# Loading the second tile's rows among the first weights, and projecting it between the first tile's attention blocks

### What is the reference?

```python
h = rms(x, norm_w); z = h @ w_in            # 1024 -> 2304 columns: q k v gate_attn u gate_pool
q, k = rms(q), rms(k)                       # per head of 64; 8 query heads, 2 key/value heads
o = softmax over the last 128 keys, with a sink per head   # banded blocks of 128 queries
p = (trailing mean of u over 2/4/8/16 positions - u) @ w_pool * pool_scale
y = x + concat(o * silu(gate_attn), p * silu(gate_pool)) @ w_out
# the sample group does the same for one position, with cached keys, values and u
```

### Which lines change?

The weight groups come in another order, and the first of them is asked for when two rather than three of tile 0's row blocks have landed. The halo rows and the sample rows are asked for when the first weight group has landed, rather than at once. The first three row blocks of tile 1 wait for two weight groups instead of seven, seven and eight, the fourth for four instead of nine; the rows of tile 2 wait for all nine as before. `START` puts tile 1's V, K, Q0, Q1 ahead of tile 0's GP groups, and the planned times of the row blocks, the attention blocks and the pooling are new, so that the lists of all engines are in another order.

```diff
-ROWS = {0: (-0.15, 1.56), HALO: (6.52, -0.44), 1: (44.0, 1.52), SMP: (2.19, 0.08), 2: (3.39, 3.22), 3: (5.46, 9.03)}
+ROWS = {0: (0.88, 2.63), HALO: (12.65, 0.75), 1: (26.1, 4.22), SMP: (1.74, 1.73), 2: (4.69, 2.13), 3: (5.85, 9.03)}
...
-WORDER = [0, 3, 4, 5, 6, 2, 1, 8, 7]
-LANDED = [1.6, 7.9, 26.4, 27.1, 32.6, 38.9, 40.5, 42.0, 45.8]
-X1GATE = [7, 7, 8, 9]
+WORDER = [0, 3, 4, 5, 6, 1, 2, 7, 8]
+LANDED = [10.0, 13.9, 26.8, 33.0, 36.5, 41.5, 42.2, 42.9, 42.9]
+X1GATE = [2, 2, 2, 4]
...
-MISC = {"att0": 37.0, "pool0": 45.0, "snk": 14.27, "kt": 12.42, "hist": 17.02, "snu": 24.79, "spl": 29.7,
-        "spp": 30.05, "ssc": 24.33, "sgs": 0.82}
+MISC = {"att0": 42.49, "pool0": 50.2, "snk": 14.87, "kt": 6.14, "hist": 19.77, "snu": 23.18, "spl": 26.35,
+        "spp": 31.53, "ssc": 24.66, "sgs": 1.44}
...
-START = [(0, K), (0, V), (0, Q0), (0, Q0 + 1), (HALO, K), (HALO, V), (0, Q0 + 3), (0, Q0 + 2), (0, GA0 + 1),
-         (0, GA0 + 2), (0, GA0), (0, GA0 + 3), (0, U0), (HALO, U0), (0, U0 + 1), (0, U0 + 2), (0, U0 + 3), (1, V),
-         (1, K), (0, GP0 + 1), (0, GP0), (0, GP0 + 2), (0, GP0 + 3), (1, Q0), (1, U0), (1, Q0 + 1), (1, U0 + 1),
-         (1, Q0 + 2), (1, U0 + 2), (1, Q0 + 3), (1, U0 + 3), (SMP, K)]
+START = [(0, V), (0, Q0 + 1), (0, K), (HALO, K), (0, Q0), (HALO, V), (0, Q0 + 3), (0, Q0 + 2), (0, GA0), (0, GA0 + 2),
+         (0, GA0 + 3), (0, GA0 + 1), (0, U0), (0, U0 + 1), (1, V), (1, K), (HALO, U0), (1, Q0), (0, U0 + 2),
+         (0, U0 + 3), (1, Q0 + 1), (0, GP0 + 2), (0, GP0 + 1), (0, GP0), (0, GP0 + 3), (1, Q0 + 2), (1, U0 + 2),
+         (1, Q0 + 3), (1, U0 + 3), (1, U0), (1, U0 + 1), (SMP, K)]
...
-            pool.wait_ge(s_xb[2], 16)
+            pool.wait_ge(s_xb[1], 16)
...
             for n in range(4):
                 h.dma_start(out=xb[n][:], in_=x_rows(n)).then_inc(s_xb[n], 16)
+            sp.wait_ge(s_win[WORDER[0]], 16)
             h.dma_start(out=ysb[0][:], in_=x_rows(XHALO)).then_inc(s_xo[0], 16)
             h.dma_start(out=ysb[1][0:N, :], in_=x_rows(XSMP)).then_inc(s_xo[1], 16)
...
                         if n >= XFIRST[1]:
-                            sp.wait_ge(s_win[WORDER[X1GATE[min(n - XFIRST[1], 3)] - 1]], 16)
+                            gate = X1GATE[n - XFIRST[1]] if n < XSMP else len(WORDER)
+                            sp.wait_ge(s_win[WORDER[gate - 1]], 16)
```

More of the change, by code:

```diff
@@ L84 @@
-BESIDE = {1: [V, K, None, Q0, None, Q0 + 1, None, U0, None, Q0 + 2, None, U0 + 2, U0 + 3, U0 + 1, None, None, Q0 + 3,
+TOOK = {"group": 1.43, "nrm": 0.25, "pp": 0.39, "xt": 0.06, "sc": 0.31, "pv": 0.5, "small": 0.17}
+LAG = {"z": 0.25, "nrm": 0.75, "ln": 0.02, "nq": 1.55, "pp": 3.8, "pp_out": 0.02, "out": 0.02, "xh": 1.43, "xt": 3.99,
+       "xe": 0.11, "sc": 0.02, "mk": 1.36, "ea": 0.08, "el": 0.71, "eb": 2.52, "mix": 3.33}
+BLOCKS = {0: (0.38, 4.3, 2.28, 4.51), 1: (0.04, 8.32, 3.06, 6.96), 2: (1.29, 6.62, 3.49, 6.66),
+          3: (-0.11, 5.43, 2.67, 5.01)}
@@ L85 @@
+BESIDE = {1: [V, K, None, Q0, None, Q0 + 1, None, U0, None, Q0 + 2, None, U0 + 3, U0 + 2, U0 + 1, None, None, Q0 + 3,
               None],
-          2: [K, None, None, None, Q0, V, U0 + 1, Q0 + 1, None, None, U0 + 2, U0, Q0 + 2, None, Q0 + 3, U0 + 3, None,
+          2: [K, None, None, None, Q0, U0 + 1, V, Q0 + 1, U0 + 2, None, None, Q0 + 2, U0, None, Q0 + 3, U0 + 3, None,
               None],
```

### What does the profiler show before the change?

One profiled execution on the slowest core, in us unless ns is written; L12 is line 12 of the kernel. 1 busy time (PEld: TensorE's weight loads), 2 busy tenths in 40 slices (PEclk: granted clock), 3 DMA queues, 4 the chain that ended last, 5 costly groups with the idle time before them and its releaser, 6 DMA issues.

```text
span 292.9 us, 5054 instructions; the slowest of 8 cores (286.8 to 292.9 us)
## 1 busy us (share of the span) xinstructions
PE 259.2 (89%) x1623; PEld 121.4 (41%) x1623; DVE 156.7 (53%) x234; ACT 162.3 (55%) x278; POOL 84.8 (29%) x84
## 2 busy tenths in 40 slices
PE   5259796866698999999999999999999999999992
PEld 1236332333543466454455345344533444433340
DVE  1651221499755773406896985124564725277651
ACT  4624675758277895357958543227685643454410
POOL 0340000164766266100130683000056470003210
PEclk9999997979799999999999998899999999999998
DMA  6799997232607997400403024027928371057774
GB/s 166 242 143 153 168 166 238 88 123 92 217 1 98 180 217 220 77 1 2 143 18 134 0 84 144 0 66 151 203 49 216 110 192 45 0 178 200 233 211 186
DMA packets 11690, 37.76 MB, mean 129 GB/s; under 512 B 1952, under 2 KB 2496, under 8 KB 11521
## 3 DMA queue, kind: packets, MB, share of 16 engines
q1 hardware_dynamic: 8111, 29.14, 34.0%
q0 software_dynamic: 3264, 8.00, 18.0%
q10 hardware_dynamic: 290, 0.30, 0.4%
HBM read 36.76 MB, written 11.21 MB: 164 GB/s over the span
## 4 chain that ended last, share of the span: by engine, by line
PE 73%; DMA 8%; ACT 7%; issue 5%; DVE 3%; DVEq 1%; POOL 0%; SPq 0%; ACTq 0%; POOLq 0%
PE B L672 36%; PE B L741 17%; DMA xb<-xh 3%; PE BS L704 3%; PE BDEN L720 3%; PE B L667 3%; DMA win<-w_in 3%; DMA xr<-xh 2%; PE BPV L724 2%; PE B L632 2%; PE B L682 2%; ACT PT L907 2%; ACT hn L836 2%; PE B L653 1%; PE B L694 1%
## 5 line engine op out<-in xcount | busy, mean ns | idle before, releaser
L672 PE MATMUL B<-hT,win 128*128 128x512 bf16 x544 | 130.8, 390 | 2.9 <-DMA win<-w_in 2.0
L672 PEld LDWEIGHTS B<-hT,win 128*128 128x128 bf16 x544 | 53.1, 100 | 67.3 <-issue 12.8
L741 PE MATMUL B<-wout,mixT 128*128 128x512 bf16 x256 | 60.6, 379 | 0.0
L1132 POOL TENSOR_TENSOR mixT<-rden,sga 128x512 bf16<-128x512 f32 x16 | 22.9, 1432 | 120.9 <-DVE rden L1026 120.9
L1012 DVE TENSOR_TENSOR PT<-PT,cstf 128x1024 bf16<-128x1024 bf16 x32 | 27.0, 844 | 30.9 <-ACT PT L907 30.7
L907 ACT ACTIVATE PT<-BS 128x1024 bf16<-128x1024 f32 x32 | 32.7, 1022 | 16.0 <-PE BS L704 13.1
L1121 POOL TENSOR_TENSOR pta<-uT 128x527 f32<-128x527 f32 x16 | 21.2, 1322 | 58.7 <-ACT uT L870 39.3
L741 PEld LDWEIGHTS B<-wout,mixT 128*128 128x128 bf16 x256 | 23.5, 98 | 28.4 <-issue 3.6
L1035 DVE TENSOR_TENSOR ysb<-B,xr 128x512 f32<-128x512 f32 (+1 forms) x34 | 23.3, 687 | 19.8 <-PE B L741 14.0
L943 DVE SCALAR_TENSOR_TENSOR hn<-xb,st,nwb_s 128x1024 bf16<-128x1024 f32 x16 | 22.1, 1383 | 4.8 <-ACT st L842 4.0
L856 ACT ACTIVATE sq<-B 128x512 bf16<-128x512 f32 (+2 forms) x22 | 12.3, 562 | 17.6 <-PE B L672 15.3
(11 more groups left out here) (121 smaller groups left out, 272.4 us busy)
## 6 DMA issues: line engine op xcount, KB each, us to landing
xb<-xh SPq DMA_DIRECT2D x16, 512.0 KB, 7.8
xr<-xh SPq DMA_DIRECT2D x16, 512.0 KB, 6.0
y<-ysb SPq DMA_DIRECT2D x16, 512.0 KB, 4.0
win<-w_in POOLq DMA_DIRECT2D x9, 512.0 KB, 18.9
wout<-w_out POOLq DMA_DIRECT2D x8, 256.0 KB, 9.1
nks<-ck SPq DMA_DIRECT2D x3, 256.0 KB, 7.8
nvs<-cv SPq DMA_DIRECT2D x3, 256.0 KB, 7.0
ysb<-xh SPq DMA_DIRECT2D x1, 512.0 KB, 10.7
```

The costliest lines, as they stand in the source:

```text
L672: ins = h.matmul(bank[:, 0:T], win[:, j, k, :], H[:, k, 0:T], start=(k == 0), stop=(k == 7))
L741: ins = h.matmul(bank[0:rows, :], mx[:, m, b * 128:b * 128 + rows], wout[:, m, nh * 512:(nh + 1) * 512], start=(m == 0), stop=(m == 7))
L1132: h.tensor_tensor(out=mixT[t % 2][:, 0:4, b * 128:(b + 1) * 128], in0=rden[:].rearrange("p (c q) -> p c q", c=4), in1=sga[:, :, b * 128:(b ...
```

### How fast was the old version?

| | before |
|---|---|
| measured | 293.99 us (293.07 to 294.84) |
| profiled execution, its own time | 294.52 us |
| span of its slowest core | 292.9 us (cores: 286.8 to 292.9) |
| TensorE busy | 259.2 us, 89% |
| ScalarE / VectorE / GpSimd busy | 162.3 / 156.7 / 84.8 us |
| chain that ended last | TensorE 73%, DMA 8%, ScalarE 7%, issue 5% |
| DMA moved | 37.76 MB, mean 129 GB/s |

### Faster or slower?

New time over old: 0.9844, so faster.

The changed kernel takes 290.36 us (289.04 to 290.64) against 293.99 us before. The ratio is 0.9844, with a 95% interval of 0.9809 to 0.9880; the two medians by themselves give 0.9877, so the gain is between 3.6 and 4.6 us. The profiled execution took 290.18 us; its slowest core spans 288.6 us (before: 292.9), with TensorE busy for 258.4 us.

What follows compares the result with a forecast made beforehand. TensorE was taken as the limit from 100 us on, busy 49.81 of 50 us. Filled gaps (6 us) and an earlier start (1 to 2 us), less 1.5 us, net about 6: 294.0 - 6 = 288.0 us, range 282.0 to 295.0.

Steps and rivals of the forecast that it cites:

- Gaps filled: TensorE between 40 and 80 us: tile 1's early projections fill 6 of 11.7 us idle between tile 0's attention blocks.
- First projection earlier: Start of the kernel: weights started a row earlier and without the halo bring the first projection forward by 1 to 2 us.
- Weights delayed by tile 1's rows: Transfer engines, full until 50 us: 2 MB of rows ahead of gate and pooling weights cost 1.5 us.
- The way to the other side: ScalarE's ordered list: late tile 1 rows block it, attention blocks start some 5 us later, about 297 us; slower: 0.18.
- The total: Whole kernel: a net gain of about 6 us that reaches the end, 294.0 to 288 us; chance of faster 0.70.

### Why was the prediction right, and which term was wrong?

**Main cause.** The change gains because tile 1's rows arrive early enough for its projections, in their new places in the lists, to fill the gaps between tile 0's attention blocks. With this part alone (early rows, new lists, new order of the weights), and the first transfers as before, the kernel took 287.23 us against 294.97 us for the kernel before on the same chip: -7.7 us. The whole change, at 290.36 us against 293.99, keeps only 3.6 us by the medians, 4.6 by the ratio. One of its parts takes 5.7 us back: the halo rows wait for the first weight group. With that wait alone removed the kernel took 284.62 us. Tile 1's values and keys stood ahead of tile 0's GP groups in the old `START` too; new there are two query groups. Early rows under the old lists, and the new order of the weights alone, were not run, so how much of the 7.7 us the lists bring is not shown.

**Gaps filled: right.** The prediction took 6 of 11.7 us of TensorE's idle time between 40 and 80 us as filled. Measured, the idle time fell to 5.1 us, so 6.6 us were filled. That the early transfer does it was shown from both sides: early rows with the old first transfers leave 4.8 us idle there, and the new lists with late rows leave 10.8 and take 299.50 us, with TensorE standing 14.18 us behind ScalarE. The prediction left the clock out: between 40 and 80 us the mean granted clock of TensorE rose from 0.87 to 1.00, and it got through 242 instead of 198 matmuls. With early rows and the old first transfers TensorE is busy for 257.0 us in all, against 259.2 before, so 2.2 of the 7.6 us between their spans (285.3 and 292.9) are faster work and not filled gaps.

**First projection earlier: right, for one of its two reasons.** Forecast were 1 to 2 us, from starting the weights a row earlier and from taking the halo rows out of their way; it came 2.55 us earlier (19.71 to 17.16). Starting the weights a row block earlier is worth 2.6 us of the total (287.23 to 284.62 us). Taking the halo rows out of the way brought the first projection forward by 0.97 us only, and the first weights took 7.50 us without them against 7.53 before.

**Weights delayed by tile 1's rows: the wrong term.** The prediction put down 1.5 us for gate and pooling weights coming later. In the changed kernel TensorE waits for no weights at all. What it missed is the halo rows: it counted holding them back as a gain alone. They were asked for at 16.73 us and took 10.76 us beside the weights and tile 1's rows. In the kernel before they were asked for at 3.40 us and took 10.7 us, so they were late because they were asked for late, and not because their transfer was slower. ScalarE reached their row sums at 14.85 us and stood there until 27.69, with the values of tile 0, finished by TensorE at 20.8 us, behind them. TensorE stood 6.39 us on the slowest core (4.6 to 6.2 us on the other seven).

The Trainium skill states in "PSUM — Partial Sum Buffer", section "Engine vs sequencer instructions", that ScalarE's queue is strictly first in, first out. The trace agrees: the copy of the finished values started at 29.43 us, right behind the halo's row statistics. In "DMA: Bandwidth & Descriptors", section "Issuing engines are not separate DMA queues", the Trainium skill states that transfers from all issuing engines interleave on the same 16 DMA engines. The trace agrees: from 9 to 40 us GpSimd's queue (the weights) took 74.3% of the 16 engines' time and SyncE's queue (the rows) 25.4%, side by side.

**The way to the other side: the right mechanism, on the wrong rows.** The prediction's case for a slower kernel was ScalarE standing in order behind late rows of tile 1 until TensorE stops. That happened, with the halo rows in their place. With the first transfers alone as changed (weights a row earlier, halo rows behind them) and nothing to fill the gaps, the kernel took 301.98 us against 294.97.

**The total.** The net of 6 us forecast was 3.6 us by the medians, and 4.3 us between the spans of the two profiled executions (292.9 and 288.6). Windows of the kernel before and then of the changed kernel, with TensorE's busy time in the first place behind the length:

```profile
20.00:40.00 20.00, 17.50 (x111) 9.14 (x110) 3.96 (x6) 10.11 (x19) 0.00 (x0) 1.00 1.05 160
40.00:80.00 40.00, 28.32 (x198) 14.50 (x196) 24.87 (x32) 25.96 (x44) 14.60 (x10) 0.87 0.53 155
80.00:100.00 20.00, 18.89 (x103) 8.26 (x102) 11.56 (x17) 15.80 (x29) 11.45 (x16) 1.00 0.54 75
```

```profile
20.00:40.00 20.00, 12.75 (x73) 6.52 (x71) 4.58 (x6) 9.70 (x20) 0.00 (x0) 0.83 1.02 218
40.00:80.00 40.00, 34.87 (x242) 15.81 (x239) 22.85 (x32) 34.89 (x57) 10.25 (x8) 1.00 0.52 130
80.00:100.00 20.00, 17.43 (x93) 7.63 (x94) 14.30 (x20) 18.21 (x33) 15.83 (x19) 1.00 0.37 48
```

TensorE's idle time fell by 6.55 us between 40 and 80 us and by 2.35 before 20 us (11.92 to 9.57); it rose by 4.75 us between 20 and 40, where it stands behind the halo rows, and by 1.46 between 80 and 100, in waits of at most 0.74 us that were not traced further. From 100 us on it fell by 0.76, and the busy time is 0.87 us less, which makes 4.3 us in all. The term that the prediction lacks is thus the 4.75 us; the 1.5 us that it put down for another cost cover a part of it by luck. Without the halo wait the gain is 2.2 times that of the whole change: 3.45% (ratio 0.9655) against 1.56% (0.9844).

**What stays open.** Putting the halo rows' steps later, with transfers as changed, took 292.51 us, no better: the wait went into TensorE's own list, 4.92 us before the halo's transposes. Whether some order could keep the late halo rows without a wait was not settled.

### What carries over to other kernels?

Before holding a transfer back, find its first reader in each engine's list and what stands behind that reader: here a transfer of 512 KB, needed for a small part of the work, held up the read-out of every finished projection. A transfer that is brought forward pays when it gives the limiting engine other work in a stretch where it waits, and here the order that uses it lost without it (299.50 us); whether the early rows would pay under the old order was not run. When a change moves several transfers, time them one by one: here one part was worth 7.7 us and another cost 5.7.

### What did the runs show of the hardware?

A long stand of TensorE was followed by slower work. Windows of the changed kernel (length, TensorE busy, granted clock, DMA share, GB/s):

```profile
24.00:25.00 1.00, 0.25 (x2) 1.00 0.88 193
...
28.00:29.00 1.00, 0.00 (x0) 0.50 1.03 233
...
33.00:34.00 1.00, 0.93 (x10) 0.50 1.13 258
...
35.00:36.00 1.00, 1.00 (x8) 1.00 1.00 184
```

TensorE had stood since 24.25 us when the granted clock fell to 0.50, its lower level of 1.2 GHz. It was still there at 33 us, with TensorE at work again, and back at 1.00 at 35 us. In between a 128x512 matmul took 0.58 instead of 0.38 us. With the halo rows asked for at once TensorE kept working there, and the clock stayed at 1.00. Over the whole execution TensorE was busy 255.3 us in that run and 258.4 in the changed kernel, for the same 1623 matmuls. So 3.1 of the 5.3 us between their spans (283.3 and 288.6) are slower work, and only the rest is longer standing. Not all of the 3.1 us belongs to this stand. The changed kernel has a second stretch at a lower granted clock, in which TensorE was busy almost throughout, and the run with the halo rows at once has none before 170 us (length, busy time of TensorE, its weight loads, VectorE, ScalarE and GpSimd, then the clock as above):

```profile
105.00:110.00 5.00, 4.98 (x71) 3.91 (x68) 3.13 (x4) 1.70 (x8) 3.41 (x3) 0.66 1.05 231
```

In the five windows from 30 to 35 us TensorE is busy for 4.0 us at 0.50 to 0.83, here for 4.98 us at 0.66; as an estimate from these, each costs about half of the 3.1 us. What brought on the second was not found.
